# Projections of q, k, v, u, z and v_A by seven products per pair of blocks, ahead of attention; attention beside the merge gates; host layouts

## What was changed

The 104 blocks of v_A, q, k, v, z_B, u and z_A are projected first, as 52 pairs. Each pair is a 2 by 2 by 2 block product (two halves of the 2048 rows, two weight blocks, two halves of tokens) done with seven products of 24 matmuls each, from sums of x quarters that are formed once and sums of weight blocks that VectorE forms for each pair; the accumulators are combined through ScalarE and VectorE. The results go to DRAM. After that, eight frames of four gate blocks (g_A, g_B) each run one head's attention; a head's q, k, v and z_B are read back from DRAM in the frame before. The 40 attention steps are spread over 64 row tiles of a frame (16 quarters) instead of 40 quarters. Then the two output products with the gates read back, and W_out. The host gives x, the near keys, w_s and the bias transposed, and the cached far keys and values in the order of the SBUF tiles; k is left transposed and put back by the host. The core of the diff:

```diff
+OPERAND = (A11, A12, S2, S1, S3, A22, S4)
+PRODUCTS = 7
+VA_PAIRS = 4
+HEAD_PAIRS = 6
+PAIRS_ALL = VA_PAIRS + HEADS * HEAD_PAIRS
...
+QUARTERS = 16
+PARTS = 64
+STEPS = 40
...
+def part_of(step):
+    return 8 * step // 5
...
+            def load_pair(p, f, k):
+                c1, c2 = pair_cols(f, k)
+                sp.wait_ge(b_split, PRODUCTS * p - 4)
+                sp.wait_ge(b_sum, 4 * p)
+                sp.dma_start(buf_a[:], half_of(w_in, 0, c1)).then_inc(b_in[0], 16)
+                sp.wait_ge(b_split, PRODUCTS * p - 2)
+                sp.dma_start(buf_b[:], half_of(w_in, 0, c2)).then_inc(b_in[1], 16)
+                sp.wait_ge(b_split, PRODUCTS * p - 1)
+                sp.dma_start(buf_c[:], half_of(w_in, 1, c1)).then_inc(b_in[2], 16)
+                sp.wait_ge(b_split, PRODUCTS * p)
+                sp.dma_start(buf_d[:], half_of(w_in, 1, c2)).then_inc(b_in[3], 16)
...
+                for u in range(QUARTERS):
+                    load_at(QUARTERS * (f - 1) + u, u,
+                            quarter_of(w_in, QB * (u % 4), COL_GA + (gate_block(f, u // 4)) * P))
...
+                    if u == 4:
+                        if not is_at(f, 1):
+                            sp.wait_ge(keys_used, (DEC_B + 1) * (f - 1))
+                        sp.dma_start(near[:], near_k[ds(f - 1, 1)].rearrange("o p c -> p (o c)")).then_inc(near_in, 16)
+                        if not is_at(f, 1):
+                            sp.wait_ge(pv_used, 8 * (f - 1))
+                        for b in range(2):
+                            load_far(f - 1, b)
+                            load_queries(f - 1, b)
+                    if u == 5:
                         load_far(f - 1, 2)
+                        if not is_at(f, 8):
+                            if not is_at(f, 1):
+                                sp.wait_ge(y_done, f - 1)
+                            load_head(f, 1 - par)
+                    for b in range(2, 8):
+                        if u == 6 + (b - 2) * 4 // 5:
+                            sp.wait_ge(far_sum, 8 * (f - 1) + b - 1)
+                            if b > 2:
+                                load_far(f - 1, b)
+                            load_queries(f - 1, b)
+                    if u == 12:
+                        sp.wait_ge(far_sum, 8 * f)
+                        load_values(f - 1, 0)
+                        load_values(f - 1, 1)
+                    if u == 13:
+                        load_values(f - 1, 2)
+                        sp.wait_ge(far_ready, 2 * f)
+                        load_values(f - 1, 3)
...
+            def load_head(h, par):
+                row = qkv[:, par, :]
+                sp.dma_start(row[:, 0:GQ].rearrange("p (g t) -> p g t", g=GROUPS),
+                             q_d[ds(h, 1)].rearrange("o g p t -> p (o g) t")).then_inc(head_in[par], 16)
+                sp.dma_start(row[:, GQ:2 * GQ].rearrange("p (g t) -> p g t", g=GROUPS),
+                             k_out[ds(h, 1)].rearrange("o g p t -> p (o g) t")).then_inc(head_in[par], 16)
+                sp.dma_start(row[:, 2 * GQ:2 * GQ + 15 * P].rearrange("p (g c) -> p g c", g=GROUPS),
+                             v_out[ds(h, 1)].rearrange("o g p c d -> p (o g) (c d)")).then_inc(head_in[par], 16)
+                sp.dma_start(zt[par], zb_d[ds(h, 1)].rearrange("o p t -> p (o t)")).then_inc(head_in[par], 16)
...
+            def product(p, j, r):
+                bank = (bank_x, bank_y, bank_x, bank_w, bank_x, bank_z, bank_w)[j]
+                pe.wait_ge(b_split, PRODUCTS * p + j + 1)
+                if j == 0 and not is_at(p, 0):
+                    pe.wait_ge(s_copied, 4 * p)
+                if j == 1 and not is_at(p, 0):
+                    pe.wait_ge(c_added, 4 * p - 3)
+                if j == 2:
+                    pe.wait_ge(s_copied, 4 * p + 1)
+                if j == 3 and not is_at(p, 0):
+                    pe.wait_ge(c_added, 4 * p)
+                if j == 4:
+                    pe.wait_ge(s_copied, 4 * p + 2)
+                if j == 6:
+                    pe.wait_ge(c_added, 4 * p + 2)
+                ring, x = (r + j) % 3, OPERAND[j]
+                for k in range(HK):
+                    if is_at(p, 0) and k in ((0, 4) if j == 0 else (0,)):
+                        pe.wait_ge(x_split, j + 1 + (j > 0 or k == 4))
+                    for t, (w, a) in enumerate(((wph, xh), (wph, xl), (wpl, xh))):
+                        done = pe.matmul(bank, w[ring][:, k, :], a[x][:, k, :],
+                                         start=(j in (0, 1, 3, 5) and k == 0 and t == 0),
+                                         stop=(k == HK - 1 and t == 2), skip_group_check=True)
+                done.then_inc(b_used, 1)
...
                 def near_scores(b):
                     if b == 0:
                         bank_free("cache")
                         pe.wait_ge(q_spread, 2 * f)
-                    pe.wait_ge(kt_split, 2 * (f - 1) + b // 4 + 1)
+                        pe.wait_ge(near_split, f)
                     if b == DEC_B - 1:
                         pe.wait_ge(far_ready, 2 * f)
...
+                for part in range(PARTS):
+                    u, n = divmod(part, QB)
+                    nb = gate_block(f, u // 4)
+                    if n == 0 and u % 4 == 0:
+                        if is_at(f, 1) and u < 8:
+                            pe.wait_ge(c_added, 4 * PAIRS_ALL)
+                            pe.wait_ge(pre_split, 1)
+                        else:
+                            pe.wait_ge(acc_read, nb - 1)
+                    quarter(QUARTERS * (f - 1) + u, u, x_of, range(QB * (u % 4), QB * (u % 4) + QB), (u // 4) % 2, n,
+                            u % 4 == 0, u % 4 == 3)
+                    for s in range(STEPS):
+                        if part_of(s) != part:
+                            continue
                         for b in range(DEC_B):
                             if s == SLOT_NEAR[b]:
                                 near_scores(b)
...
+            def round_product(p, j, r):
+                if not (isinstance(p, int) and PRODUCTS * p + j < 3):
+                    act.wait_ge(b_used, PRODUCTS * p + j - 2)
+                if j in (0, 1, 6):
+                    act.wait_ge(b_in[(0, 2)[j] if j < 2 else 3], 16 * (p + 1))
+                else:
+                    act.wait_ge(b_sum, 4 * p + (3, 1, 2, 4)[j - 2])
+                copy(wph[(r + j) % 3][:], w_of[j][:]).then_inc(b_round, 1)
...
+            def low(out, src, hi):
+                return v.tensor_tensor(out, src, hi.bitcast(F32), ALU.subtract)
+            def split_product(p, j, r):
+                dve.wait_ge(b_round, PRODUCTS * p + j + 1)
+                ring = (r + j) % 3
+                low(wpl[ring][:], w_of[j][:], wph[ring][:]).then_inc(b_split, 1)
+            def sum_1(p):
+                dve.wait_ge(b_in[0], 16 * (p + 1))
+                dve.wait_ge(b_in[1], 16 * (p + 1))
+                if not is_at(p, 0):
+                    dve.wait_ge(b_split, PRODUCTS * p - 3)
+                v.tensor_tensor(buf_e[:], buf_a[:], buf_b[:], ALU.add).then_inc(b_sum, 1)
+            def sum_3(p):
+                dve.wait_ge(b_in[3], 16 * (p + 1))
+                dve.wait_ge(b_sum, 4 * p + 1)
+                v.tensor_tensor(buf_b[:], buf_b[:], buf_d[:], ALU.add).then_inc(b_sum, 1)
+            def sum_2(p):
+                dve.wait_ge(b_split, PRODUCTS * p + 1)
+                dve.wait_ge(b_sum, 4 * p + 2)
+                v.tensor_tensor(buf_a[:], buf_a[:], buf_b[:], ALU.add).then_inc(b_sum, 1)
+            def sum_4(p):
+                dve.wait_ge(b_split, PRODUCTS * p + 2)
+                dve.wait_ge(b_sum, 4 * p + 3)
+                v.tensor_tensor(buf_c[:], buf_c[:], buf_a[:], ALU.add).then_inc(b_sum, 1)
...
+            def pair(p, f, k, r, par, prev):
+                last = is_at(f, 7) and k == HEAD_PAIRS - 1
+                for j in range(PRODUCTS):
+                    if is_at(p, 0) and j < 5:
+                        split_operand(j + 2)
+                    if j == 5:
+                        add(p, par, 2, bank_w, s3, 1, 1, PRODUCTS * p + 4, 4 * p + 3)
+                    if j < 5:
+                        split_product(p, j + 2, r)
+                    elif not last:
+                        if j == 6:
+                            sum_3(p + 1)
+                        split_product(p + 1, j - 5, r + PRODUCTS)
+                    if j == 0:
+                        if prev:
+                            add_12(p - 1, 1 - par)
+                        sum_4(p)
+                    if j == 2:
+                        stage_free(f, k)
+                        add(p, par, 1, bank_y, s1, 0, 0, PRODUCTS * p + 2, 4 * p + 1)
+                    if prev:
+                        after(j, p, prev, par)
+                    if j == 4 and not last:
+                        sum_1(p + 1)
+                    if j == 6:
+                        add(p, par, 3, bank_z, s1, 0, 1, PRODUCTS * p + 6, 4 * p + 4)
```

(178 more changed lines are left out.)

1705 lines of the change are left out of this document (792 added, 913 removed).

## The program it belongs to

```python
h = x @ w_in + b_in                      # 2048 x 17408: 136 blocks of 128 columns
q, k, v, z_b, u, v_a, z_a, g_a, g_b = split(h)   # q, k, v: 3 groups x 8 heads x 128
q, k = rope(q), rope(k)
o_b  = dilated attention in 3 groups (128,1), (512,4), (2048,16), merged by log-sum-exp
       # the sample rows also read cached keys and values of 512 past positions
y_a  = gelu(u) * (tril(w_s) @ layer_norm(gelu(v_a)) + b_s) * silu(z_a)
y_b  = o_b * silu(z_b)
m    = sigmoid(g_a) * (y_a @ w_o_a) + sigmoid(g_b) * (y_b @ w_o_b)
y    = layer_norm(alpha * x + m @ w_out)
```

## The kernel as it stood

| | before |
|---|---|
| median of three runs | 2540.52 us |
| profiled execution, its own time | 2542.9 us |
| its span | 2541.3 us |
| TensorE busy (PE) | 2466.8 us, 97% |
| VectorE busy (DVE) | 1155.5 us, 45% |
| ScalarE busy (ACT) | 790.1 us, 31% |
| moved by DMA | 316.05 MB, mean 124 GB/s |
| granted TensorE clock, mean | 0.988 of full |

### Its profile

How to read it: one execution, slowest core, us unless ns; L and a number is a source line. 1 busy time by engine, 2 the same in 40 slices (tenths; PEclk the granted TensorE clock), 3 DMA queues, 4 the chain that set the end, 5 groups by cost and what they waited for, 6 DMA issues and landing times.

```text
span 2541.3 us, 52189 instructions
## 1 busy us (share of the span) xinstructions
PE 2466.8 (97%) x19274; PEld 2429.0 (96%) x19274; DVE 1155.5 (45%) x1897; ACT 790.1 (31%) x1308; POOL 135.9 (5%) x191
## 2 busy tenths in 40 slices
PE   8999999999999999999999999999999999999993
PEld 7999999999999999999999999999999999999993
DVE  4356465574554744646546363332222323234336
ACT  3233323323233233332333433332222322223221
POOL 0000000000000000000000020000000000001013
PEclk9999999999999999999999999999999999999997
DMA  6356373563654635637456252232222222224332
GB/s 169 95 164 173 101 212 110 162 185 85 185 156 123 198 99 161 186 95 205 131 153 188 77 132 77 78 113 83 82 83 83 83 83 81 81 82 138 102 102 80
DMA packets 524239, 316.05 MB, mean 124 GB/s; under 512 B 30440, under 2 KB 505728, under 8 KB 523776
## 3 DMA queue, kind: packets, MB, share of 16 engines
q1 hardware_dynamic: 514480, 286.44, 39.2%
q0 software_dynamic: 9552, 26.94, 3.4%
HBM read 294.38 MB, written 18.87 MB: 123 GB/s over the span
## 4 chain that ended last, share of the span: by engine, by line
PE 86%; SPq 5%; issue 3%; DVE 3%; DMA 1%; ACT 1%; DVEq 0%; ACTq 0%
PE acc L612 75%; PE scp L729 3%; PE turn L631 2%; SPq L392 2%; PE scp L715 2%; SPq L406 1%; PE scp L703 1%; DMA qb<-q_scratch 1%; SPq L373 1%; SPq L389 1%; PE scp L705 1%; DVE res L1618 1%; SPq L402 0%; DVE res L1605 0%; DVE far_t L1256 0%
## 5 line engine op out<-in xcount | busy, mean ns | idle before, releaser
L612 PE MATMUL acc<-xh,wh 128*128 128x288 f32 x4864 | 1064.2, 300 | 6.1 <-ACT zt L942 3.4
L612 PE MATMUL acc<-xl,wh 128*128 128x288 f32 x4864 | 1043.9, 296 | 0.0
L612 PE MATMUL acc<-xh,wl 128*128 128x288 f32 x4864 | 1043.8, 296 | 0.0
L1211 DVE TENSOR_TENSOR wl<-raw,wh 128x512 fp32r<-128x512 f32 x672 | 463.8, 691 | 1161.2 <-ACT wh L933 1033.1
L933 ACT ACTIVATE wh<-raw 128x512 fp32r<-128x512 f32 x672 | 424.1, 631 | 1478.7 <-PE acc L612 1475.1
L612 PEld LDWEIGHTS acc<-xh,wh 128*128 128x128 f32 x4864 | 782.0, 190 | 8.9 <-issue 6.3
L612 PEld LDWEIGHTS acc<-xh,wl 128*128 128x128 f32 x4864 | 786.2, 189 | 0.0
L612 PEld LDWEIGHTS acc<-xl,wh 128*128 128x128 f32 x4864 | 785.7, 189 | 0.0
L612 PE MATMUL acc<-yl,wh 128*128 128x288 f32 x512 | 109.8, 296 | 0.0
L612 PE MATMUL acc<-yh,wl 128*128 128x288 f32 x512 | 109.7, 295 | 0.0
L612 PE MATMUL acc<-yh,wh 128*128 128x288 f32 x512 | 109.7, 295 | 0.0
(11 more groups left out here) (195 smaller groups left out, 1504.0 us busy)
## 6 DMA issues: line engine op xcount, KB each, us to landing
raw<-in_w_in SPq DMA_DIRECT2D x544, 256.0 KB, 3.0
qb<-q_scratch SPq DMA_DIRECT2D x64, 512.0 KB, 3.3
far<-in_cache_k_w SPq DMA_DIRECT2D x64, 256.0 KB, 3.4
cache<-in_cache_v_w SPq DMA_DIRECT2D x64, 256.0 KB, 3.0
raw<-in_w_out SPq DMA_DIRECT2D x64, 256.0 KB, 2.8
far<-in_cache_k_w SPq DMA_DIRECT2D x256, 32.0 KB, 2.6
qb<-q_scratch SPq DMA_DIRECT2D x256, 32.0 KB, 2.9
cache<-in_cache_v_w SPq DMA_DIRECT2D x256, 32.0 KB, 2.2
```

What stands on the lines that cost most here:

```text
L612: done = pe.matmul(accv[p][:, h, :], w[:, u % 4, n, :], x[:, k, h * HALF:(h + 1) * HALF], start=(first and n == 0 and t == 0), stop=(last ...
L1211: v.tensor_tensor(wl[:, u % 4, :, :], raw[:, u % 4, :, :], wh[:, u % 4, :, :].bitcast(F32), ALU.subtract).then_inc(w_split, 1)
```

## On the chip

The edit cost 6.6% of the run time.

The kernel after takes 2707.93 us (median of four runs, 2705.11 to 2711.36) where the kernel before took 2541.31 us beside it. The ratio is 1.0657, with a 95% interval of 1.0638 to 1.0675: slower by 166.6 us. The profiled execution took 2706.24 us, its span is 2704.5 us.

What follows compares the result with a forecast made beforehand. TensorE was taken to bound the kernel before; 2541 - 166 - 30 + 15 + 185 = 2545, with part of 40 us for links 2555. It predicted 2550 us, in 8 of 10 cases 2440 to 2640, slower with 0.58.

Steps and rivals of the forecast that it cites:

- softmax links: In each of eight frames, links with less work between them make TensorE wait 5 us, 40 us, counted only in part.
- The first stage: Seven-product projections of 104 blocks: 1248 fewer matmuls, 166 us less, with TensorE still setting the pace.
- 15 us of waits: In the seven-product stage, an allowance of 15 us for the first pair and the ring of three buffers.
- The wait for the far keys: Before step 17's near score in each of eight frames, TensorE waits 22 to 25 us, about 185 us.
- The stretch behind the wait: Frame work after step 17: no term of its own; softmax links were put at 5 us per whole frame, 40 us.
- 80 us of matmuls each: Each frame shrinks from 166 us to about 51 us of gates and 28 us of attention, 80 us.
- The sum: Whole kernel: 2541 - 166 - 30 + 15 + 185 = 2545, and with part of the 40 us 2555 us.
- the turns of keys and x: Turns of keys, w_s and x, about 200 in all, go away: some 25 to 35 us less.

## Looking back

### Why the prediction was right and wrong

The direction was right and the largest loss was the one forecast, but 2550 us with 2640 as the upper end was too low: the time is 2707.93 us. The step that failed is a term of the sum: 5 us a frame for softmax links with less work between them, 40 us, of which only about 10 were counted, where the links and the splits of cached values took 81 us. Two more terms were put at nothing: the slower clock behind TensorE's pauses, about 63 us, and the start of the first frame, 24 us.

**The first stage: right.** The step was that 104 blocks need 8736 matmuls instead of 9984, which at 0.133 us is 166 us less, with TensorE setting the pace. In the trace TensorE is busy 1189.6 of the first 1229 us, with 28.7 us of waiting for VectorE, all of it in the first 60 us; 15 us of waits were allowed. Running one product's matmuls twice, which gives the count of eight again, cost 192.6 us, so nothing else hides them and the seven products gain their 166 us.

**The wait for the far keys: right, and the largest single loss.** The step was that cached far keys share a buffer with the cached values of the head before, that about 12 MB must pass from there to the near score of the last sequence, that this takes nearer 50 us while TensorE has work for 27, and that it waits 22 to 25 us in each of eight frames, 185 us. The trace shows 48.8 us from the last output to the far keys' copy, 12.6 MB in the main queue in that time, and 165.1 us of waiting in eight frames, 20.6 us each. With the far keys' loads and vector work left out for seven heads the kernel took 2568.97 us, 139 us less. With only the next head's load moved behind the far keys it took 2652.33 us, 55.6 us less. VectorE's own work is 30 of the 48.8 us, but TensorE is busy for nearly as long; the wait is mostly transfers, for which VectorE stands idle for 17.5 us of the frame looked at, and still for 8.7 us with the head's load away.

**The stretch behind the wait: mis-sized, and the reason for the miss.** The eight frames took 997 us, where 80 us of matmuls each, 185 us of waits and the 10 us counted for links make 835. The sum came to 2555 us, which the kernel missed by 153 us: these 162 us, less about 9 by which the sum was too high outside the frames. The 162 us are in the trace in two parts. First, idle time: TensorE waits 291 us in the frames, 96 us more than the 195 that were counted. Softmax links are 59.4 us of it (47.8 before the turns of probabilities, 11.6 before the products with values), splits of cached values 21.4, splits of gate weights 16.4 and the late loads of the first frame 23.9, while the far keys took 20 less than forecast. The waits for gate weights are not links: they vanished when only the next head's load was moved back in the queue. Second, the clock: TensorE is busy for 706 us on what was put at 640. Its granted clock is 0.85 over the frames, where in the kernel before it was 0.98 to 1.00 in every stretch between 20 and 2400 us. Laid against the trace's record of the clock, 125 of the 706 us are at the lower of the two levels (1.2 GHz against 2.4), and at the upper one they would be 63 us less, an estimate: the matmuls were sized rightly and the clock was left out. The same matmuls took 695.7 us at a mean clock of 0.87 with the head's load moved, and 691.7 us at 0.91 without the far keys. No run held the clock at full through a whole frame, so what of the 63 us would come off the kernel's time is not shown.

**How the waits and the clock belong together.** Every frame has one long wait and several of 1 to 4 us, and the granted clock falls to about half (1.2 GHz against 2.4) behind the longer ones: 0.61 in the 7.8 us behind the wait for the far keys. This agrees with the Trainium skill, "TensorE: Matmul & The Clock Gate", section "HAM oscillation — how this bites in real kernels": a kernel that stops for data in every tile pays the return to full clock every time anew. But shortening the long wait alone gives little of it back. With 130 matmuls run inside the wait, pauses of 1.0 to 3.7 us were left, and the mean clock of the first 8 us behind them was 0.77 instead of 0.71; it stayed at 1.00 only behind the pause of 1.0 us. That kernel took 2713.4 us, 5.5 more. And with the far keys left out the stretch from their copy to the head's output was 73.6 us in the frame looked at, against 74.1: what it loses doesn't shrink with the wait ahead of it.

**The main cause of the measured outcome.** The change saved 166 us of TensorE's products, besides some 30 us (an estimate) for the turns of keys and x, and put all of attention beside 32 gate blocks instead of 80 projection blocks. The 51 us of gates in a frame don't cover what 128 us of projections covered: the frames took 997 us for 640 us of work, 357 us lost where 196 were saved, and that is the 167 us by which the kernel is slower, within 6 us. The largest part is the wait for the far keys, 165 us of TensorE's idle time. Leaving the far keys out for seven heads gave 139 us; it is not enough by itself to explain the 167 us, because without it the kernel still stood 1.1% above before. The rest is the idle time of the softmax links and the value splits, 81 us, seen in the trace alone and taken away by no experiment, the start of the first frame, 24 us, the waits for gate weights, 16 us, and the slower clock. Moving more row tiles ahead of the wait, meant to test the links, delayed VectorE's far products too (2815.68 us), so how much the links would give is left open.

### What to carry to other kernels

When a bounding engine's work is cut by moving it elsewhere, look at what that work used to hide: a chain that fits under 128 us of matmuls must be held against 51, as a length, from the moment when its buffer comes free. Do it for each wait of the chain, and add the clock for each pause that TensorE makes. A load that is needed only in the next frame belongs behind the loads that are needed now: moving one here gave 55.6 us.

### What the runs showed of the hardware

In one frame a pause of TensorE of about 3 us was followed by 7.4 us at 0.58 of the clock, no less than a pause of 20 us (7.8 us at 0.61). Over eight frames the first 8 us behind pauses of 1.0 to 3.7 us had a mean clock of 0.77, and behind pauses of 18.5 to 22.2 us 0.71. The DMA engines moved 3.62 MB in 10 us, 362 GB/s, with about seven eighths of the bytes in rows of 2.3 to 4 KB. Divided by the queue's share of the engines (1.054) that is 343 GB/s; in the kernel before, with rows of 512 bytes for the most part, the same division gave 289 GB/s. The Trainium skill, "DMA: Bandwidth & Descriptors", section "Bandwidth", gives about 358 GB/s for each core when both cores of a memory stack stream, and up to 425 GB/s for one alone, for transfers issued from GpSimd; one core runs here, and the 362 GB/s don't contradict it.
